# Second mixer of a two-block network: attention steps set between projections, value tiles and partial output products

### What is the reference?

```python
def neighbourhood_attention(q, k, v, rpb):        # 8 x 64 grid of tokens, window 8 x 16
    ...
    def row_fn(i):
        rs = jnp.clip(i - kh // 2, 0, rows - kh)
        k_win = lax.dynamic_slice_in_dim(kg, rs, kh, axis=1)[:, :, col_idx]
        v_win = lax.dynamic_slice_in_dim(vg, rs, kh, axis=1)[:, :, col_idx]
        q_row = lax.dynamic_index_in_dim(qg, i, axis=1, keepdims=False)
        sc = jnp.einsum('bjhd,bajkhd->bhjak', q_row, k_win).astype(jnp.float32) * scale
        ...
        sc = (sc + bias[None]).reshape(bsz, nh, GRID_W, kh * kw)
        pr = jax.nn.softmax(sc, axis=-1).reshape(bsz, nh, GRID_W, kh, kw).astype(v.dtype)
        return jnp.einsum('bhjak,bajkhd->bjhd', pr, v_win)
    ...

def c_mixer(xn, w_in, rpb, w_out):
    bsz, s, _ = xn.shape
    q, k, v = jnp.split(xn @ w_in, 3, axis=-1)
    shp = (bsz, s, C_HEADS, HEAD_DIM)
    o = neighbourhood_attention(q.reshape(shp), k.reshape(shp), v.reshape(shp), rpb)
    return o.reshape(bsz, s, C_OUT) @ w_out

def first_block(...):
    h = x
    for i in range(DEPTH):                          # DEPTH = 2
        h = h + 0.5 * swiglu(rmsnorm(h, norm_ffn1[i]), ffn1_w_gate[i], ffn1_w_up[i], ffn1_w_down[i])
        hn = rmsnorm(h, norm_mix[i])
        j = i // 2
        if i % 2 == 0:
            h = h + ab_mixer(hn, w_in_ab[j], sink_a[j], w_out_ab[j], pos)
        else:
            h = h + c_mixer(hn, w_in_c[j], rpb_c[j], w_out_c[j])
        h = h + 0.5 * swiglu(rmsnorm(h, norm_ffn2[i]), ffn2_w_gate[i], ffn2_w_up[i], ffn2_w_down[i])
        gate = jax.nn.sigmoid(rmsnorm(h, norm_ple[i]) @ w_ple_gate[i])
        h = h + gate * (p[i] @ w_ple_proj[i])
    return rmsnorm(h, norm_final)
```

### What does the change do?

The second mixer no longer runs projections, values, attention and output product one after another. Only the first two query and key tiles are made ahead of the attention. Behind attention step t comes one piece: for t below 28 a value tile of the current four heads or a query or key tile of the next ones, and from t = 28 on parts of the first three output tiles, whose banks are held. The attention result goes to buffers of its own, the high part over the query tiles already used. Weight blocks are ordered and brought in the new order, with biases between them; ScalarE and VectorE evict pieces and convert weights between their own attention steps. `pe_attention`, `act_attention` and `dve_attention` get a hook `between`, and `pe_values` and `act_values` are cut into single tiles.

```diff
@@ -284,12 +284,17 @@
 
     a = z.copy()
     m = k.c = Kernel()
-    m.q, m.k = [a.buf(512, "qc") for _ in range(8)], [a.buf(512, "kc") for _ in range(8)]
+    m.k = [a.buf(512, "kc") for _ in range(8)]
     m.v = a.buf(4096, "vc").rearrange("p (i c) -> p i c", i=4)
+    assert a.at == z.at + 8 * 1024
+    out_hi = a.copy()
+    m.q = [a.buf(512, "qc") for _ in range(8)]
+    m.out = [(out_hi.buf(512, "att_hi", F32R), a.buf(512, "att_lo", F32R)) for _ in range(8)]
     m.bias = [a.buf(768, "bias") for _ in range(4)]
     m.rT = a.buf(8, "rT")
     m.xe, m.rstd_edge = [a.pair("xe_c", P) for _ in range(KT)], a.buf(P, "rstd_edge")
     m.att = AttentionMap(a, 256, 3)
+    assert a.at <= SBUF_END
 
     a = after_xb.copy()
     m = k.ple = Kernel()
@@ -454,8 +459,7 @@
     add_ffn(1)
     add_ple(0)
     add_ffn(2)
-    add("c_qk", [ins["w_c_qk"][j] for j in range(8)], 2048)
-    add("c_v", [ins["w_c_v"][j] for j in range(4)], 2048)
+    add("c", [b for g in range(4) for b in (ins["w_c_qk"][2 * g], ins["w_c_qk"][2 * g + 1], ins["w_c_v"][g])], 2048)
     add("c_out", [ins["w_c_out"][j] for j in range(4)], 2048)
     add_ffn(3)
     add_ple(1)
@@ -826,26 +830,34 @@
 
 
 def pe_values(k, st, g, b, width, x, sel, ready=(), edge=None):
+    for i in range(4):
+        pe_value(k, st, g, i, b, width, x, sel, ready, edge)
+
+
+def pe_value(k, st, g, i, b, width, x, sel, ready=(), edge=None):
     pe, e, L = k.pe, k.pe.e, k.led
     w = views(part(k, b), "p (k c) -> p k c", k=KT)
     pe.wait_ge(*L.at("w_lo", b))
+    bank, freed = k.banks.take(("v", st, g, i), ("v_out", st, g, i))
+    pe.wait_ge(*L.at(*freed))
+    for j in range(KT):
+        for name in ready:
+            pe.wait_ge(*L.at(name, st, j))
+        lhs = edge[j] if edge and i == 0 else each(lambda p: sel(p, i), x[j])
+        last = three(e, bank[:, 0:width], lhs, at(w, j), j, KT)
+    last.then_inc(L.up("v", st, g, i, also=[("w_used", b)] if i == 3 else []))
+
+
+def act_values(k, st, g, width, dst, rcol, turned=1):
     for i in range(4):
-        bank, freed = k.banks.take(("v", st, g, i), ("v_out", st, g, i))
-        pe.wait_ge(*L.at(*freed))
-        for j in range(KT):
-            for name in ready:
-                pe.wait_ge(*L.at(name, st, j))
-            lhs = edge[j] if edge and i == 0 else each(lambda p: sel(p, i), x[j])
-            last = three(e, bank[:, 0:width], lhs, at(w, j), j, KT)
-        last.then_inc(L.up("v", st, g, i, also=[("w_used", b)] if i == 3 else []))
-
-
-def act_values(k, st, g, width, dst, rcol, turned=1):
+        act_value(k, st, g, i, width, dst, rcol, turned)
+
+
+def act_value(k, st, g, i, width, dst, rcol, turned=1):
     act, e, L = k.act, k.act.e, k.led
-    for i in range(4):
-        act.wait_ge(*L.at("v", st, g, i))
-        act.wait_ge(*L.at("rT", st, turned))
-        e.activation(dst(i), k.banks.of("v", st, g, i)[:, 0:width], ACT.Copy, scale=rcol(i)).then_inc(L.up("v_out", st, g, i))
+    act.wait_ge(*L.at("v", st, g, i))
+    act.wait_ge(*L.at("rT", st, turned))
+    e.activation(dst(i), k.banks.of("v", st, g, i)[:, 0:width], ACT.Copy, scale=rcol(i)).then_inc(L.up("v_out", st, g, i))
 
 
 
@@ -856,7 +868,7 @@
     return math.prod(keys.shape[1:])
 
 
-def pe_attention(k, st, m, units):
+def pe_attention(k, st, m, units, between=None):
     pe, e, L = k.pe, k.pe.e, k.led
     n = len(units)
     for t in range(n + 5):
@@ -908,9 +920,11 @@
                         last = e.matmul(banks[par][:, off:off + w], q, keys, start=True, stop=True)
                     off += w
                 last.then_inc(L.up("scores", st, t, z))
-
-
-def act_attention(k, st, m, units):
+        if between:
+            between(t)
+
+
+def act_attention(k, st, m, units, between=None):
     act, e, L = k.act, k.act.e, k.led
     n = len(units)
     for t in range(n + 6):
@@ -956,7 +972,7 @@
         pool.e.tensor_tensor(out[1], m.ot[s % 3], out[0].bitcast(F32), ALU.subtract).then_inc(L.up("att_out", st, s))
 
 
-def dve_attention(k, st, m, units):
+def dve_attention(k, st, m, units, between=None):
     dve, e, L = k.dve, k.dve.e, k.led
     n = len(units)
     for t in range(n + 6):
@@ -1155,11 +1173,14 @@
         last.then_inc(L.up("out", st, m, also=[("w_used", b)] if m % 2 else []))
 
 
-def act_out(k, st, nx, b0, gain, x, free):
+NEXT_OUT = {0: 1, 2: 2, 4: 3, 6: 4}
+
+
+def act_out(k, st, nx, b0, gain, x, free, ahead=NEXT_OUT):
     act, L = k.act, k.led
     for m in range(KT):
-        if m % 2 == 0:
-            act_weight(k, b0 + m // 2 + 1)
+        if m in ahead:
+            act_weight(k, b0 + ahead[m])
         if st == "mg" and m == 0:
             act_table(k, "root", ACT.Sqrt)
         if st == "mg" and m == 7:
@@ -1175,11 +1196,11 @@
     act.e.activation(k.ex.xn[i], k.h[i], ACT.Copy, scale=vec(k, gain, i)).then_inc(L.up("h_scaled", nm, i))
 
 
-def dve_out(k, st, nx, b0, gain, x):
+def dve_out(k, st, nx, b0, gain, x, ahead=NEXT_OUT):
     dve, e, L = k.dve, k.dve.e, k.led
     for m in range(KT):
-        if m % 2 == 0:
-            dve_weight(k, b0 + m // 2 + 1)
+        if m in ahead:
+            dve_weight(k, b0 + ahead[m])
         dve.wait_ge(*L.at("out", st, m))
         if st == "mg":
             dve.wait_ge(*L.at("h_final", m))
@@ -1211,8 +1232,8 @@
                               mask=[[m.bias[h % 4][:, place * 256:(place + 1) * 256]] for h in (2 * t, 2 * t + 1)],
                               mask_ready=[("bias_in", 2 * t), ("bias_in", 2 * t + 1)],
                               v=[[m.v[:, j, h * 64:h * 64 + 64] for j in (a, z)] for h in (2 * t, 2 * t + 1)],
-                              out=cols(k.xa[t], slice(i * P, (i + 1) * P)),
-                              ready=[("proj_out", "c", t), ("proj_out", "c", 8 + t)], v_ready=[("v_out", "c", t // 2, 3)]))
+                              out=cols(m.out[t], slice(i * P, (i + 1) * P)),
+                              ready=[("proj_out", "c", 2 * t), ("proj_out", "c", 2 * t + 1)], v_ready=[("v_out", "c", t // 2, 3)]))
     return units
 
 
@@ -1243,51 +1264,127 @@
     e.dma_start(k.c.bias[h % 4], k.ins["rpb"][h]).then_inc(L.up(f"bias_in{h % 4}", h, by=16, also=[("bias_in", h)]), 16)
 
 
+def c_block(k, t):
+
+    return k.first["c"] + 3 * (t // 2) + t % 2
+
+
+def c_ahead(k, t):
+
+    return k.first["c"] + 3 * (t // 8) + {0: 3, 4: 4, 6: 5}[t % 8] if t % 8 in (0, 4, 6) and t <= 28 else None
+
+
+def c_piece(t):
+
+    if not 0 <= t < 28:
+        return None
+    g, p = (t + 4) // 8, (t + 4) % 8
+    return ("v", t // 8, t % 8) if t % 8 < 4 else ("qk", 2 * g + p // 2, p % 2)
+
+
+C_OUT_PARTS = {28: ((0, 0, 4),), 29: ((1, 0, 4),), 30: ((2, 0, 4),), 31: ((0, 4, 5), (1, 4, 5)), 32: ((2, 4, 5),),
+               33: ((0, 5, 6), (1, 5, 6), (2, 5, 6)), 35: ((0, 6, 7), (1, 6, 7)), 36: ((2, 6, 7),)}
+
+
 def pe_c(k, nm, nx):
-    m, b = k.c, k.first
-    pe_heads(k, "c", nm, k.xa, [(b["c_qk"] + j, 2) for j in range(8)], None, lambda: pe_norm(k, nm))
+    pe, e, L, m = k.pe, k.pe.e, k.led, k.c
+
+    def project(t, z):
+        b = c_block(k, t)
+        w = views(part(k, b), "p (a k c) -> p a k c", a=2, k=KT)
+        pe.wait_ge(*L.at("w_lo", b))
+        bank, freed = k.banks.take(("proj", "c", 2 * t + z), ("proj_out", "c", 2 * t + z))
+        pe.wait_ge(*L.at(*freed))
+        for i in range(KT):
+            pe.wait_ge(*L.at("x_lo", nm, i))
+            last = three(e, bank[:, :], at(w, z, i), k.xa[i], i, KT)
+        last.then_inc(L.up("proj", "c", 2 * t + z, also=[("w_used", b)] if z else []))
+
+    def out_part(n, lo, hi):
+        b = k.first["c_out"] + n // 2
+        w = views(part(k, b), "p (a k c) -> p a k c", a=2, k=KT)
+        pe.wait_ge(*L.at("w_lo", b))
+        if lo == 0:
+            bank, freed = k.banks.take(("out", "c", n), ("h", nx, n), True)
+            pe.wait_ge(*L.at(*freed))
+        bank = k.banks.of("out", "c", n)
+        for i in range(lo, hi):
+            pe.wait_ge(*L.at("att_out", "c", 4 * i + 3))
+            last = three(e, bank[:, :], at(w, n % 2, i), m.out[i], i, KT)
+        if hi == KT:
+            last.then_inc(L.up("out", "c", n, also=[("w_used", b)] if n % 2 else []))
+            k.banks.back("out", "c", n)
+
+    def between(t):
+        piece = c_piece(t)
+        if piece and piece[0] == "v":
+            g, i = piece[1:]
+            pe_value(k, "c", g, i, k.first["c"] + 3 * g + 2, 256, k.xa, key_tile, ("edge_hi", "edge_lo"), m.xe)
+        elif piece:
+            project(*piece[1:])
+        for n, lo, hi in C_OUT_PARTS.get(t, ()):
+            out_part(n, lo, hi)
+
+    for t in range(2):
+        for z in range(2):
+            project(t, z)
+            if t == z == 0:
+                pe_norm(k, nm)
     pe_rstd_turn(k, "c", nm)
-    for g in range(4):
-        pe_values(k, "c", g, b["c_v"] + g, 256, k.xa, key_tile, ("edge_hi", "edge_lo"), k.c.xe)
-    pe_attention(k, "c", m.att, c_units(k))
-    pe_out(k, "c", nx, b["c_out"], k.xa, lambda i: ("att_out", "c", 4 * i + 3))
```

(82 more changed lines are left out.)

### What did one profiled run look like?

One profiled execution on the slowest core, in us unless ns is written; L12 is line 12 of the kernel. 1 busy time (PEld: TensorE's weight loads), 2 busy tenths in 40 slices (PEclk: granted clock), 3 DMA queues, 4 the chain that ended last, 5 costly groups with the idle time before them and its releaser, 6 DMA issues. The chain is left out here.

```text
span 3318.4 us, 46903 instructions
## 1 busy us (share of the span) xinstructions
PE 3219.3 (97%) x20286; PEld 2468.8 (74%) x20286; DVE 1527.3 (46%) x2217; ACT 1068.0 (32%) x1596; POOL 308.7 (9%) x365
## 2 busy tenths in 40 slices
PE   9999999999999999999999999979999999989988
PEld 7888887888888888889788888758877888434332
DVE  5443556644435544332754434685567544201112
ACT  4222226432224322222732223553344323200001
POOL 1000131200001000000300001211111301100000
PEclk9999999999999999999999999989999999999999
DMA  4222441122233222332222222301010323899998
GB/s 144 102 90 90 145 143 40 39 102 89 90 96 113 102 89 90 96 107 108 84 97 94 98 88 98 106 20 49 3 65 20 105 99 124 345 427 425 425 427 336
DMA packets 62799, 448.77 MB, mean 135 GB/s; under 512 B 8705, under 2 KB 10369, under 8 KB 32641
## 3 DMA queue, kind: packets, MB, share of 16 engines
q1 hardware_dynamic: 62592, 445.76, 35.9%
HBM read 438.39 MB, written 2.10 MB: 133 GB/s over the span
## 5 line engine op out<-in xcount | busy, mean ns | idle before, releaser
L569 DVE TENSOR_TENSOR w_lo<-slot,w_hi 128x2048 fp32r<-128x2048 f32 (+4 forms) x243 | 487.1, 2005 | 331.6 <-ACT w_hi L560 329.3
L167 PE MATMUL bank<-xa,w_hi 128*128 128x512 f32 x1368 | 535.9, 392 | 1.2 <-DVE w_lo L3170 1.1
L168 PE MATMUL bank<-xa,w_hi 128*128 128x512 f32 x1368 | 532.4, 389 | 0.0
L169 PE MATMUL bank<-xa,w_lo 128*128 128x512 f32 x1368 | 532.3, 389 | 0.0
L560 ACT ACTIVATE w_hi<-slot 128x2048 fp32r<-128x2048 f32 (+4 forms) x243 | 406.1, 1671 | 335.5 <-PE bank L169 326.3
L167 PE MATMUL bank<-xb,w_hi 128*128 128x512 f32 x832 | 324.7, 390 | 0.7 <-DVE w_lo L569 0.6
L168 PE MATMUL bank<-xb,w_hi 128*128 128x512 f32 x832 | 323.7, 389 | 0.0
L169 PE MATMUL bank<-xb,w_lo 128*128 128x512 f32 x832 | 323.7, 389 | 0.0
L167 PEld LDWEIGHTS bank<-xa,w_hi 128*128 128x128 f32 x1368 | 256.8, 188 | 63.1 <-issue 5.4
L169 PEld LDWEIGHTS bank<-xa,w_lo 128*128 128x128 f32 x1368 | 256.8, 188 | 53.8
L168 PEld LDWEIGHTS bank<-xa,w_hi 128*128 128x128 f32 x1368 | 256.8, 188 | 53.4 <-issue 1.2
(11 more groups left out here) (511 smaller groups left out, 4872.4 us busy)
## 6 DMA issues: line engine op xcount, KB each, us to landing
slot<-in_w_gu SPq DMA_DIRECT2D x87, 1024.0 KB, 4.7
slot<-in_exp_gate SPq DMA_DIRECT2D x25, 2048.0 KB, 15.2
slot<-in_exp_up SPq DMA_DIRECT2D x24, 2048.0 KB, 15.0
slot<-in_exp_down SPq DMA_DIRECT2D x24, 2048.0 KB, 15.8
slot<-in_w_dn SPq DMA_DIRECT2D x64, 704.0 KB, 4.0
slot<-in_w_gate SPq DMA_DIRECT2D x24, 768.0 KB, 4.3
xe<-in_exp_up SPq DMA_DIRECT2D x8, 2048.0 KB, 13.4
xe<-in_exp_down SPq DMA_DIRECT2D x8, 2048.0 KB, 15.2
```

Of the source, the lines that this page charges most:

```text
L167: e.matmul(out, w[0], x[0], start=(j == 0), stop=False)
L168: e.matmul(out, w[0], x[1], start=False, stop=False)
L169: return e.matmul(out, w[1], x[0], start=False, stop=(j == n - 1))
L569: dve.e.tensor_tensor(lo, slot(k, b), hi.bitcast(F32), ALU.subtract).then_inc(L.up("w_lo", b))
```

### What were the times without the change?

| what | value |
|---|---|
| time, median of three | 3319.7 us |
| profiled execution, span | 3318.4 us |
| TensorE busy | 3219.3 us (97%) |
| weight loads busy | 2468.8 us (74%) |
| VectorE busy | 1527.3 us (46%) |
| ScalarE busy | 1068.0 us (32%) |
| GpSimd busy | 308.7 us (9%) |

### What was expected?

TensorE was taken to set the pace. A gain of 14 us in the attention steps, less 1.5 us for switches and 1 us at the end, gave 11.5 us: 3308 us forecast, range 3301 to 3315.

### What happened to the run time?

New time over old: 1.0025, so close to no change.

The changed kernel takes 3325.3 us (median of 15 runs, 3322.9 to 3328.7) against 3317.1 us for the kernel before, measured beside it: ratio 1.0025, 95% interval 1.0018 to 1.0032. It is slower by 8 us, where 11.5 us less had been forecast. The 3319.7 us from which the forecast started is the median of the first three of the 15 runs of the kernel before.

A forecast was written before the change was run, and what follows sets the result against it.

The forecast's parts named there:

- 14 us of gain from 18.7 us: Second mixer's 32 attention steps: filling the weight loader's 18.7 us idle time saves 0.45 us a step, 14 us.
- two steps, some 4 us, for the softmax: Attention steps: two steps between dependent TensorE operations gave the softmax 4 us before, some 13 us after the change.
- The cost of a switch: Attention with pieces: 28 added switches between small and large matmuls, perhaps 0.05 us each, give back 1.5 us.
- 1 us for the last low part of the attention result: End of attention: little work left to cover the last denominator product to last low part; 1 us given back.
- several microseconds of room: Conversions of weights and biases: claimed to have several microseconds of room, with no loss counted.
- VectorE busy for a third of the time: Projections, value tiles and output product around attention: VectorE and ScalarE busy a third of the time, TensorE throughout.
- The labels of a wait for the softmax: Attention steps: waits for scores and transposed probabilities, 6.5 and most of 4.3 us, should go.
- TensorE was full before and after: Second mixer: TensorE full before and after, so the whole 11.5 us gain lies on the path.
- held banks and queued conversions: Tail's three held banks and conversions ahead of scores stall TensorE over 0.5 us a step: 3324 us; chance of slower 0.03.

### Why was the prediction wrong?

**The main cause.** TensorE did not wait in the old attention steps, so there was nothing to fill. A step took 2.03 us before, and 2.04 us in the changed kernel, where a projection or value tile behind every step leaves the softmax 5.1 or 7.7 us a step. The change therefore took next to nothing off the path, and each piece put between two steps added a change of the shape in which TensorE's array is used: a step with a projection took 0.22 us more than step and projection by themselves (7.69 against 2.03 + 5.44 us), one with a value tile 0.19 us more (5.09 against 2.03 + 2.87 us). The mixer lost 8.0 us: 2.7 in the projections, 2.7 in the values, 1.5 in seven groups of output parts, 1.9 in two waits of the tail and some 0.4 in small terms, less 1.2 that the attention gained, mostly in its first steps, which had waited. With the 28 pieces in groups of four, all conversions and evictions kept, projections and values took 4.2 us less and the kernel 3321.1 against 3325.3 us.

**The step that failed.** The prediction took 14 us of gain from 18.7 us in which the weight loader stood idle ahead of the transposes, the product with the values and the scores, some 11 us of it labelled with a wait for ScalarE or VectorE. In the changed kernel the labels were gone and the same groups showed 18.9 us of idle time. The old trace and the program had said so. The signals in question had been given long before: the exponentials ended 2.3 us ahead of the transposes that needed them, and the transposed probabilities were copied 2.1 us ahead of their product. The prediction itself counted two steps, some 4 us, for the softmax. The matmul rows of the same window were busy in 64.9 of 65.8 us. And the end of the old attention, with fewer stages in flight, kept the spacing (0.49, 0.32 and 0.58 us a group). The loader stands idle where a group follows one of another shape: its load then starts together with its matmul (both at 1504.75 us ahead of the product with the values), and another engine whose operation ended about then is named, though it ended no wait. The Trainium skill, "Perfetto Trace Analysis", section "Identifying the Most-Contended Engine", calls matmul busy time a bad measure of the distance to the limit and would have MFU (the share of peak arithmetic) and the busy share of weight loads read instead. MFU was not worked out here; the loader's share, 71%, pointed to room that taking waits away does not give.

**The cost of a switch.** It was put at 0.05 us as an estimate and measured 0.22 us for a projection and 0.19 us for a value tile, four times that. The prediction counted a switch between small and large matmuls; the runs show a change of shape. With the scores done ahead of the transposes, a piece follows full 128x128 transposes and not 64-row scores, and adds no change of shape. The time then fell by 6.6 us to 3318.7 us (5.4 us in the mixer), and a piece cost 0.02 us (projection) or nothing (value tile). The same order in the kernel before changed nothing that can be measured (3315.3 against 3316.8 us, ratio 0.9997, interval 0.9988 to 1.0006; step 2.03 us), so it is not the order by itself. Nor is it the going from float32 matmuls to split operands, which is there at every piece in both orders. This mixer is still 2.6 us longer than the old one, and the output product at its end alone takes 3.6 us more (47.3 against 43.7). The Trainium skill, "TensorEngine Tiling (Array Packing)", section "Key Properties", states that changing the tiling mode drains TensorE; these steps agree with it: 0.2 us for one more change of shape and nothing where their number stays.

**The tail.** The forecast gave it 1 us for the last low part of the attention result; 0.9 us was measured, so that term was right. A second wait was missed, under "several microseconds of room": VectorE's conversion of the third output weight block ended late and held TensorE up for 1.0 us. It started at 1682.63 us, when ScalarE's half had ended, and that half stood behind ScalarE's work on finished output tiles; that three tiles finishing at once made it late is likely, but no run tests it. The prediction had VectorE busy for a third of the time in the old output product; its own row shows 53% (50.57 of 95.4 us). The tail is not the main cause: with all partial output products undone the kernel took 3323.7 us, 1.6 us less, and 6.2 us stayed lost in the mixer. 3.65 us came back in the output product, and 1.6 us of it went to a weight conversion in front of a step that no longer had a filler.

**What was right.** The labels of a wait for the softmax went, no bank and no bias became a wait in the steady steps, and TensorE was full before and after. The last of these is what should have settled the question: where an engine waits for no other, an interleaving has no wait to fill, and it can still add changes of shape. The way by which the prediction saw the kernel get slower, held banks and queued conversions that stall TensorE by over 0.5 us a step, did not happen: the time came near its 3324 us for another reason.

### What carries over to other kernels?

Before filling the waits of a stage, look up in the program which signal each group waits for and in the trace when it was given: one that came a step early ends no wait, whatever releaser the profile names. Then take the start-to-start spacing of the engine's own groups in a stretch where nothing can be waiting, such as the drain, and compare it with the steady step; only the difference is there to be had. Idle time of the weight loader under unbroken matmuls is not such a difference. If work must be interleaved all the same, count the changes of the array's shape in one round with and without it, and put it next to matmuls of its own shape, or else in few and large groups.

### What did the runs show of the hardware that was not expected?

- One more change between the shapes 128x64, 128x128 and 64x128 in a step cost TensorE 0.22 us (with a projection behind the scores) or 0.19 us (with a value tile). Behind the transposes, where the number of changes stayed at three, the same pieces cost 0.02 and -0.01 us, although they also change from float32 matmuls to split operands and back.
- Start times place this cost in several groups, so a group's own spacing misleads. Four transposes took 0.58 us in front of 64-row or 64-column matmuls and 0.41 us in front of 128x128 ones, while the first matmul of the piece behind them took 0.32 us and not 0.23, and so did its last in front of the 64-column product. Only whole steps add up.
- At such a border the weight loader does not run ahead; 0.17 us of its idle time stands there as "issue" (ahead of the transposes and of the scores in the changed kernel).
- Leaving a stream of 128x128 value tiles for the 64-column product or the 64-row scores took 0.21 us from start to start, leaving it for 128x128 transposes 0.12 us, the value tiles' own spacing.
